# Moving the angle products, conv halos and constant columns of z from ScalarE to GpSimd, with new instruction orders on every engine

## What was changed

`angles`, `halo`, `z_const` and `z_h0` leave ScalarE's list and stand in GpSimd's. The angle products of a block, four ScalarE instructions of 128 columns, become one GpSimd product of 512 columns; multiplications by zero become memsets. The waits on them move to new semaphores. The lists of TensorE, ScalarE, VectorE, GpSimd and SyncE are put into new orders for the first stage.

```diff
-        KWA, FCA, BDA = sig("kwa"), sig("fca"), sig("bda")
+        KWA, FCA, BDA, ANP = (sig(n) for n in ("kwa", "fca", "bda", "anp"))
+        HAP, ZHP = sig("hap"), sig("zhp")
...
-                    e.wait_ge(*ZHA(("h", j)))
+                    e.wait_ge(*ZHP(("h", j)))
                     if j < 2:
-                        e.wait_ge(*ZHA(("c", j)))
+                        e.wait_ge(*ZHP(("c", j)))
...
             tr(0, 4)
+            tr(0, 5)
             u(0, 0)
+            u(2, 0)
             u(1, 0)
-            tr(0, 5)
-            u(2, 0)
+            u(3, 0)
             tr(0, 6)
             tr(0, 7)
-            u(3, 0)
+            tr(0, 8)
+            u(2, 1)
+            u(1, 1)
+            tr(0, 9)
             u(0, 1)
-            tr(0, 8)
-            tr(0, 9)
-            u(1, 1)
             tr(0, 10)
             u(3, 1)
-            u(2, 1)
+            tr(0, 11)
+            tr(0, 12)
             u(0, 2)
-            tr(0, 11)
+            tr(0, 13)
+            u(2, 2)
+            tr(0, 14)
             u(1, 2)
-            u(2, 2)
-            tr(0, 12)
-            tr(0, 13)
             u(3, 2)
-            tr(0, 14)
             tr(0, 15)
+            u(0, 3)
+            u(3, 3)
             tr(0, 16)
-            u(0, 3)
+            u(1, 3)
             u(2, 3)
-            u(1, 3)
-            u(3, 3)
             u(0, 4)
...
             ends(3)
             y_out(2, 0)
             y_out(2, 1)
+            bm(2, 0)
             y_out(2, 2)
-            bm(2, 0)
             bm(2, 1)
             y_out(2, 3)
             bm(2, 2)
             bm(2, 3)
+            bm(2, 4)
             y_out(3, 0)
-            bm(2, 4)
+            bm(3, 0)
+            ends_sample()
+            bm(3, 1)
             y_out(3, 1)
-            bm(3, 0)
-            bm(3, 1)
+            bm(3, 2)
             y_out(3, 2)
-            ends_sample()
-            bm(3, 2)
             bm(3, 3)
             y_out(3, 3)
             bm(3, 4)
...
-            def angles(j):
-                if j == 0:
-                    e.wait_ge(*PV("F16"))
-                if j >= 2:
-                    e.wait_ge(*LV(("sm", j - 2)))
-                for k in range(4):
-                    pr = 4 * j + k
-                    e.activation(out=SIN[j % 2][:, k, :], in_=IOTA, func=AF.Copy, scale=F16[:, pr:pr + 1]).then_inc(
-                        TBA.sem, TBA.up(("a", j, k)))
...
-            def halo(j):
-                v = VX[j % 2]
-                if j == 0:
-                    e.wait_ge(*LDCC(0))
-                e.wait_ge(*VXV((j, 4)))
-                e.copy(out=v[:, 0:2, 1:NCP], in_=v[:, 8:10, NH1:NC_ - 1]).then_inc(HAL.sem, HAL.up(("f", j)))
-                e.copy(out=v[:, 0:2, NH1:NC_], in_=v[:, 8:10, 0:NCP]).then_inc(HAL.sem, HAL.up(("s", j)))
-                e.mul(out=v[:, 0:2, 0:1], in_=PARA[:, 0:2].unsqueeze(2), mul=0.0).then_inc(HAL.sem, HAL.up(("z", j)))
-                e.copy(out=v[:, 0:2, NCP:NH1], in_=CCH[:, j, :, :]).then_inc(HAL.sem, HAL.up(("c", j)))
-                e.copy(out=OSC[:, j, :, 1:1 + NSB], in_=v[:, 8:10, NCP:NH1]).then_inc(HAL.sem, HAL.up(("os", j)))
-                e.copy(out=OSC[:, j, :, 0:1], in_=v[:, 8:10, NC_ - 1:NC_]).then_inc(HAL.sem, HAL.up(("o", j)))
...
-            def z_const(i):
-                e.wait_ge(*BTP((0, 1, 3)))
-                e.mul(out=ZR[i][:, :, :, 0:1], in_=PARA[:, 0:8].rearrange("p (a b c) -> p a b c", a=2, b=4),
-                      mul=0.0).then_inc(ZHA.sem, ZHA.up(("c", i)))
-
-            def z_h0(j):
-                if j >= 2:
-                    e.wait_ge(*YP((j - 2, 3)))
-                else:
-                    e.wait_ge(*LDH0(0))
-                    e.wait_ge(*BTP((0, 1, 3)))
-                e.copy(out=ZR[j % 2][:, :, :, NCP:NH1], in_=H0[:, :, 4 * j:4 * j + 4, :]).then_inc(
-                    ZHA.sem, ZHA.up(("h", j)))
...
             exps()
+            sq0(0)
             powers()
-            sq0(0)
             sq0(1)
...
-                e.wait_ge(*TBA(("a", j, 3)))
+                e.wait_ge(*ANP(j))
...
-                    e.wait_ge(*HAL(("o", j - 2)))
+                    e.wait_ge(*HAP(("o", j - 2)))
...
-                    e.wait_ge(*HAL(("c", j)))
+                    e.wait_ge(*HAP(("c", j)))
...
+            xn0(0, 2)
             b_bar()
-            xn0(0, 2)
+            xt(0, 1)
             xn0(2, 2)
-            pb3()
-            xt(0, 1)
+            pb1()
             xt(0, 3)
             xn0(4, 2)
-            turn(0)
             pb0()
-            xt(0, 5)
-            pb1()
             xn0(6, 2)
             pb2()
+            xt(0, 5)
             xn0(8, 2)
             xt(0, 7)
+            tb0()
+            pb3()
+            xn0(10, 2)
             xt(0, 9)
-            xn0(10, 2)
-            tb0()
+            turn(0)
+            xn0(12, 2)
+            xt(0, 11)
+            xn0(14, 2)
+            xt(0, 13)
             tb1()
-            xt(0, 11)
-            xn0(12, 2)
-            xn0(14, 2)
+            unturn(0)
+            turn(1)
+            xt(0, 15)
             xn0(16, 1)
-            xt(0, 13)
-            xt(0, 15)
             b8(0)
-            unturn(0)
-            b8(1)
             far_half(0)
             clr0()
+            b8(1)
             far_half(1)
-            clp()
             vx(0, 0)
             vx(0, 1)
...
+            scan_part(2, 4)
             vx(3, 2)
-            scan_part(2, 4)
+            vx(3, 3)
             scan_part(3, 0)
-            vx(3, 3)
+            mix(2, 0)
+            vx(3, 4)
             scan_part(3, 1)
-            vx(3, 4)
-            taps(2, 0)
             scan_part(3, 2)
-            mix(2, 0)
             scan_part(3, 3)
             scan_part(3, 4)
             mix(2, 1)
             mix(2, 2)
-            taps(3, 1)
             mix(2, 3)
             mix(2, 4)
+            taps(3, 1)
             taps(3, 0)
             mix(3, 0)
             mix(3, 1)
+            zn()
             mix(3, 2)
             mix(3, 3)
-            zn()
             mix(3, 4)
...
+            def angles(j):
+                if j == 0:
+                    e.wait_ge(*PV("F16"))
+                if j < 2:
+                    e.wait_ge(*LDPA(0))
+                else:
+                    e.wait_ge(*LV(("sm", j - 2)))
+                j4 = slice(4 * j, 4 * j + 4)
+                e.tensor_tensor(out=t3(SIN[j % 2]), in0=IOTA.unsqueeze(1).to_broadcast([128, 4, NCP]),
+                                in1=F16[:, j4].unsqueeze(2).to_broadcast([128, 4, NCP]), op=MUL).then_inc(
+                    ANP.sem, ANP.up(j))
+
+            def halo(j):
+                v = VX[j % 2]
+                if j == 0:
+                    e.wait_ge(*LDCC(0))
+                e.wait_ge(*VXV((j, 4)))
+                e.tensor_copy(out=v[:, 0:2, 1:NCP], in_=v[:, 8:10, NH1:NC_ - 1]).then_inc(HAP.sem, HAP.up(("f", j)))
+                e.tensor_copy(out=v[:, 0:2, NH1:NC_], in_=v[:, 8:10, 0:NCP]).then_inc(HAP.sem, HAP.up(("s", j)))
+                e.memset(v[:, 0:2, 0:1], 0.0).then_inc(HAP.sem, HAP.up(("z", j)))
+                e.tensor_copy(out=v[:, 0:2, NCP:NH1], in_=CCH[:, j, :, :]).then_inc(HAP.sem, HAP.up(("c", j)))
+                e.tensor_copy(out=OSC[:, j, :, 1:1 + NSB], in_=v[:, 8:10, NCP:NH1]).then_inc(HAP.sem, HAP.up(("os", j)))
+                e.tensor_copy(out=OSC[:, j, :, 0:1], in_=v[:, 8:10, NC_ - 1:NC_]).then_inc(HAP.sem, HAP.up(("o", j)))
+
+            def z_const(i):
+                e.wait_ge(*BTP((0, 1, 3)))
+                e.memset(ZR[i][:, :, :, 0:1], 0.0).then_inc(ZHP.sem, ZHP.up(("c", i)))
+
+            def z_h0(j):
+                if j >= 2:
+                    e.wait_ge(*YP((j - 2, 3)))
+                else:
+                    e.wait_ge(*LDH0(0))
+                    e.wait_ge(*BTP((0, 1, 3)))
+                e.tensor_copy(out=ZR[j % 2][:, :, :, NCP:NH1], in_=H0[:, :, 4 * j:4 * j + 4, :]).then_inc(
+                    ZHP.sem, ZHP.up(("h", j)))
...
             ident()
+            angles(0)
+            angles(1)
             load_win(0)
             load_win(1)
             load_win(2)
...
             near_b(0)
             load_win(4)
             bd_zero()
+            load_win(5)
+            load_win(6)
             near_b(1)
-            load_win(5)
+            load_win(7)
+            halo(0)
             kw0()
-            load_win(6)
-            load_win(7)
+            load_win(8)
+            z_h0(0)
             near_c(0)
-            load_win(8)
+            load_win(9)
+            near_c(1)
+            z_const(0)
+            z_const(1)
             samples(0)
-            near_c(1)
-            load_win(9)
+            far_c(0)
+            load_win(10)
+            far_c(1)
+            angles(2)
+            far_c(2)
+            last_state(0)
+            halo(1)
+            load_win(11)
+            far_c(3)
             samples(1)
-            load_win(10)
-            far_c(0)
-            load_win(11)
```

(205 more changed lines are left out.)

75 lines of the change are left out of this document (29 added, 46 removed).

## What the kernel has to compute

```python
def short_conv_group(b_g, c_g, xc, conv_past, conv_w):
    L = xc.shape[1]
    v = c_g * xc
    v_ext = jnp.concatenate([conv_past.astype(v.dtype), v], axis=1)
    conv = sum(conv_w[k] * v_ext[:, k:k + L] for k in range(CONV_W))
    return b_g * conv, v_ext[:, L:]
...
def s5_group(u, h0_re, h0_im, lam_re, lam_im, log_dt, b_re, b_im, c_re, c_im, d_skip, w_glu, b_glu):
    f32 = jnp.float32
    bsz, L, _ = u.shape
    uf = u.astype(f32).reshape(bsz, L, N_GROUPS, SSM_H)
    lam = lax.complex(lam_re.astype(f32), lam_im.astype(f32))
    dt = jnp.exp(log_dt.astype(f32))[:, None]
    lam_bar = jnp.exp(lam * dt)
    b_mat = lax.complex(b_re.astype(f32), b_im.astype(f32))
    b_bar = ((lam_bar - 1.0) / lam)[..., None] * b_mat
    c_mat = lax.complex(c_re.astype(f32), c_im.astype(f32))
    bu = jnp.einsum('gph,blgh->blgp', b_bar, uf.astype(jnp.complex64))
    h0 = lax.complex(h0_re.astype(f32), h0_im.astype(f32))
    bu = bu.at[:, 0].add(lam_bar * h0)
    a = jnp.broadcast_to(lam_bar, bu.shape)
    _, h = lax.associative_scan(_ssm_combine, (a, bu), axis=1)
    y = jnp.einsum('ghp,blgp->blgh', c_mat, h).real + d_skip.astype(f32).reshape(N_GROUPS, SSM_H) * uf
    z = jax.nn.gelu(y.reshape(bsz, L, W_SSM))
    gate = jax.nn.sigmoid(z @ w_glu.astype(f32) + b_glu.astype(f32))
    out = (z * gate).astype(u.dtype)
    h_last = h[:, -1]
    return out, jnp.real(h_last).astype(h0_re.dtype), jnp.imag(h_last).astype(h0_re.dtype)
...
def hybrid_layer(x, conv_past, h_re, h_im, norm_mix, w_in, conv_w, lam_re, lam_im, log_dt,
                 b_re, b_im, c_re, c_im, d_skip, w_glu, b_glu, w_out,
                 norm_ffn, w_gate, w_up, w_down):
    xn = rms_norm(x, norm_mix)
    proj = xn @ w_in
    b_g, c_g, xc, u = jnp.split(proj, [W_CONV, 2 * W_CONV, 3 * W_CONV], axis=-1)
    conv_out, conv_new = short_conv_group(b_g, c_g, xc, conv_past, conv_w)
    ssm_out, hr, hi = s5_group(u, h_re, h_im, lam_re, lam_im, log_dt, b_re, b_im,
                               c_re, c_im, d_skip, w_glu, b_glu)
    x = x + jnp.concatenate([conv_out, ssm_out], axis=-1) @ w_out
    hn = rms_norm(x, norm_ffn)
    x = x + (jax.nn.silu(hn @ w_gate) * (hn @ w_up)) @ w_down
    return x, conv_new, hr, hi
```

## Baseline

| | |
|---|---|
| median of 3 runs | 783.92 us (782.98 to 915.61) |
| the profiled execution | 787.15 us, span of its slowest core 785.6 us |
| TensorE busy | 736.3 us, 94% of the span |
| VectorE busy | 339.3 us |
| ScalarE busy | 274.8 us |
| GpSimd busy | 75.1 us |
| chain that ended last | TensorE 91%, VectorE 3%, DMA 2% |
| granted TensorE clock, mean per core | 0.984 to 0.989 |

### One profiled run, no edit

One profiled execution on the slowest core, in us unless ns is written; L12 is line 12 of the kernel. 1 busy time (PEld: TensorE's weight loads), 2 busy tenths in 40 slices (PEclk: granted clock), 3 DMA queues, 4 the chain that ended last, 5 costly groups with the idle time before them and its releaser, 6 DMA issues.

```text
span 785.6 us, 12615 instructions; the slowest of 8 cores (775.4 to 785.6 us)
## 1 busy us (share of the span) xinstructions
PE 736.3 (94%) x4434; PEld 385.1 (49%) x4434; DVE 339.3 (43%) x526; ACT 274.8 (35%) x599; POOL 75.1 (10%) x114
## 2 busy tenths in 40 slices
PE   0689999989699999999999999999999999999997
PEld 0355565545345555555555555555555444444444
DVE  4899867899148883221221221221221132233323
ACT  5779888663164443111111111111111021111112
POOL 1022235124000001000000000000000000000000
PEclk9999999998889999999999999999999999999999
DMA  8914486448767875224224224224220233333322
GB/s 240 274 59 139 73 170 98 92 93 157 168 223 253 261 203 111 46 41 76 45 41 79 44 41 79 43 41 81 41 40 1 108 107 108 108 108 107 108 81 81
DMA packets 41518, 83.83 MB, mean 107 GB/s; under 512 B 3952, under 2 KB 20336, under 8 KB 41456
## 3 DMA queue, kind: packets, MB, share of 16 engines
q1 hardware_dynamic: 30656, 58.49, 23.7%
q0 software_dynamic: 10368, 24.12, 19.0%
q10 hardware_dynamic: 432, 0.41, 0.2%
HBM read 84.10 MB, written 23.02 MB: 136 GB/s over the span
## 4 chain that ended last, share of the span: by engine, by line
PE 91%; DVE 3%; DMA 2%; issue 2%; ACT 1%; DVEq 0%; SPq 0%; ACTq 0%
PE PSUM L469 41%; PE PSUM L483 19%; PE PSUM L311 15%; PE PSUM L454 8%; PE PSUM L291 2%; PE PSUM L443 1%; PE PSUM L617 1%; DVE XN L1075 1%; DMA z_s<-UG 1%; DMA PART<-parb 1%; PE PSUM L412 1%; PE PSUM L354 1%; DMA MIX<-z_s 1%; PE PSUM L370 1%; PE PSUM L406 0%
## 5 line engine op out<-in xcount | busy, mean ns | idle before, releaser
L469 PE MATMUL PSUM<-XT,WGU 128*128 128x436 bf16 (+1 forms) x1760 | 324.0, 347 | 0.0
L469 PEld LDWEIGHTS PSUM<-XT,WGU 128*128 128x128 bf16 x1760 | 171.8, 98 | 151.2
L1211 DVE TENSOR_TENSOR ACT<-PSUM,SIL 128x436 bf16<-128x436 f32 (+1 forms) x110 | 67.2, 611 | 252.6 <-PE PSUM L469 252.3
L483 PE MATMUL PSUM<-WD,ACT 128*128 128x512 bf16 x704 | 152.1, 379 | 1.0 <-DVE ACT L1211 1.0
L998 ACT ACTIVATE SIL<-PSUM 128x436 f32<-128x436 f32 (+1 forms) x110 | 58.6, 532 | 259.0 <-PE PSUM L469 258.9
L311 PE MATMUL PSUM<-XT,WIN 128*128 128x436 bf16 (+1 forms) x640 | 130.1, 363 | 0.1
L483 PEld LDWEIGHTS PSUM<-WD,ACT 128*128 128x128 bf16 x704 | 68.8, 98 | 84.3 <-issue 1.4
L311 PEld LDWEIGHTS PSUM<-XT,WIN 128*128 128x128 bf16 x640 | 63.1, 101 | 58.5 <-issue 7.3
L623 ACT ACTIVATE JNK<-X1R 128x1024 bf16<-128x1024 f32 x16 | 16.9, 1057 | 130.5 <-DVE X1R L1452 130.5
L454 PE MATMUL PSUM<-WOUT,MIX 128*128 128x512 bf16 x272 | 61.6, 382 | 0.0
L1452 DVE TENSOR_TENSOR X1R<-PSUM,X1R 128x512 f32<-128x512 f32 x32 | 22.1, 691 | 79.8 <-PE PSUM L483 79.8
(11 more groups left out here) (164 smaller groups left out, 505.5 us busy)
## 6 DMA issues: line engine op xcount, KB each, us to landing
WGU<-wgu POOLq DMA_DIRECT2D x22, 512.0 KB, 5.1
XR<-x SPq DMA_DIRECT2D x17, 512.0 KB, 12.8
X<-x SPq DMA_DIRECT2D x17, 512.0 KB, 5.8
x_s<-X SPq DMA_DIRECT2D x17, 512.0 KB, 3.5
X1R<-x_s SPq DMA_DIRECT2D x17, 512.0 KB, 4.2
y<-YO SPq DMA_DIRECT2D x16, 512.0 KB, 2.9
WD<-wd POOLq DMA_DIRECT2D x22, 256.0 KB, 5.9
WIN<-win POOLq DMA_DIRECT2D x16, 256.0 KB, 5.4
```

Of the source, the lines that this page charges most:

```text
L469: mm = e.matmul(PSUM[:, b, 0:hi - lo], lhsT=WGU[f % 3][:, gi, k, :], rhs=XT[:, k, lo:hi], start=(k == 0), stop=(k == 7))
L483: mm = e.matmul(PSUM[:, b, :], lhsT=ACT_[f][:, t * 128:(t + 1) * 128], rhs=WD[f][:, half * 512:(half + 1) * 512], start=(f == 0), stop=(f ...
L1211: e.tensor_tensor(out=ACT_[f][:, lo:hi], in0=PSUM[:, b, 0:hi - lo], in1=SIL[(5 * f + q) % 2][:, 0:hi - lo], op=MUL).then_inc(ACV.sem, ACV. ...
```

## A guess before measuring

TensorE was taken as the bound, busy 736.3 of 785.6 us, so only its idle time could be given back. Sum: 783.9 - 2 - 4 + 2 = 780 us, between 773 and 789.

## Timing with the edit

The kernel now needs 0.55% less time.

The changed kernel takes 779.0 us (median of 6 runs, 778.4 to 780.77), the kernel before 783.2 us beside it. The ratio is 0.9945, with a 95% interval of 0.9934 to 0.9957: a gain of 4.2 us by the medians. The profiled execution took 779.8 us, its slowest core (6) 778.2 us. Most kernels here have some slow runs, up to 925 us, in which the cores of one die or both show a lower granted clock (0.81 to 0.87 in one of 923.92 us); the ratios and their intervals leave them out, while the medians do not.

A forecast was written before the change was run, and what follows sets the result against it.

The forecast's parts named there:

- The start: At the kernel's start: TensorE can start about 2 us sooner, the first normalisation no longer standing behind six b_bar products.
- The other waits for normalised tiles: TensorE, first stage: of the other 10.5 us behind normalised tiles, some 4 us come back.
- New waits on VectorE: Slices after the last tile's transpose, VectorE over 90% busy: part returns as waits for its products, about 2 us.
- The transfer of z: End of the first stage: TensorE's wait behind the last transfer of z stays at 6 us.
- The move off ScalarE: Some 14 us of angle products, halo copies and z columns leave ScalarE; by itself worth next to nothing.
- The sizes: Some 14 us removed from ScalarE; on GpSimd, four angle products at about 1.4 us each, halos perhaps 1.5 us each.
- The way to the other side: halo(3) behind the output weight load stops TensorE; with a delayed halo(1), 4 to 8 us come back, kernel 788 us.

## Afterwards

### Why the prediction was right, and which of its terms were not

The prediction said 780 us, and the kernel took 779.0 us; it forecast 4 us of gain, and 4.2 us were measured. The sum came out, but several terms were wrong and cancelled.

**The main cause.** TensorE starts 3.1 us sooner, because x is loaded first and the first normalisation no longer stands behind the b_bar products, and the new lists of the tile phase, while the 17 tiles are normalised and transposed, keep that lead. TensorE's tile transposes stand ahead of its blocks of u, so VectorE, which normalises all 17 tiles, waits 0.0 us for TensorE where it waited 3.7 us before, and two more blocks of u run ahead of the last transpose. The products for the tables (`k_table`), the first milestone behind the tile phase, begin 3.4 us sooner (95.1 to 91.7 us), which is most of the 4.2 us. Neither part does it alone: with only the first steps changed the kernel took 782.25 us instead of 782.77 us (ratio 0.9989), and with only them put back in the changed kernel 782.53 us (0.9992), though there TensorE started 1.1 us later than in the kernel before. With the first steps and the tile phase together, and nothing else, it took 780.35 us against 782.79 us (0.9964), about two thirds of the gain. With the first steps and one transpose moved ahead of two blocks of u, VectorE's wait behind these two blocks was gone and the tables began 1.9 us sooner than with the first steps alone, but 781.53 us (0.9982) is not told apart from either neighbour.

**The start, forecast at 2 us: right in kind, too small.** It was 3.1 us as a median over the cores. The b_bar products account for 2.4 us of it on the cores of the two pages, where six products of 0.42 us had stood ahead of the first normalisation. The rest comes from ahead of them: VectorE's first instruction, which waits for the small parameter load on another queue, came at 6.3 instead of 7.1 us (medians); it is 6.1 to 6.4 us in the kernels that issue the load of x first, and 6.8 to 7.1 us in the three others.

**The other waits for normalised tiles, forecast to fall by 4 us: wrong.** On the slowest cores they fell from 10.5 to 8.7 us, and a new wait of 2.4 us for ScalarE came beside them, so no idle time came back there. The step that failed is the premise under it, that all the first stage can give back is TensorE's idle time. Over the whole kernel TensorE's idle time was 49.3 us before and 49.7 us after on the slowest cores.

**What stood in its place: shorter busy time, by the granted clock, which the prediction left out.** On cores 0 to 3 the last `y_out` ends 3.0 us sooner as a mean. The start gives 3.0 us, waits behind it take back 3.2 us, and TensorE is busy 3.2 us less for the same work. In the first 240 us it lost 7.5 us at half the clock before and 3.2 us after (mean of eight cores); between 20 and 80 us it was 1.9 us and then 0.0 us. Sixteen matmuls of 436 columns took 5.58 us mostly at half the clock and 3.12 us at the full one. In the kernel before, the granted clock of core 4 was 0.77 of full speed from 180 to 190 us, in a stretch at half the clock that began 0.9 us after a wait of 2.0 us. The Trainium skill, page "TensorE: Matmul & The Clock Gate", section "Part 1: The HAM clock gate", says that the array runs at 1.2 GHz after it has been idle and at 2.4 GHz when busy; the trace agrees in that the lower level came behind a wait. That the clock is part of the gain rests on all eight kernels showing it by their orders, and not on a run that changed the clock alone; which of the waits brings the clock down is not shown. Less time at half the clock is not enough either: the changed kernel with its first steps put back lost only 3.2 us of it, and gained 0.6 us by the ratio.

**New waits on VectorE, forecast at 2 us: 3 us.** They went from 3.5 to 6.5 us. The prediction's reason, that VectorE is over 90% busy in the slices behind the tile phase, held for part of them only: its digits there are 9, then 8, 6, 7, 8, and 9 again from 157 us on.

**The transfer of z, forecast to stay at 6 us: right,** at 7.0 us; the other cores show 3.9 to 6.4 us.

**The move off ScalarE, forecast to be worth next to nothing: wrong, both ways.** By itself it made the kernel 1.6 us slower (ratio 1.0020). On the core whose profile was read, the first two angle products fell on two products of VectorE, which took 0.97 and 1.09 us instead of 0.44 us, right ahead of the first normalisation, and TensorE started 0.9 us later (median). The Trainium skill, page "SBUF — State Buffer", section "SBUF: two separate sides", says that a VectorE operation with two inputs in SBUF and a GpSimd operation that reads SBUF exclude each other, the later one being blocked; the trace agrees. In the new orders GpSimd's two products do not wait for a load on most cores: on core 6 they run from 10.25 to 12.24 us, while VectorE waits for ScalarE until 12.29 us, and on all eight cores VectorE's two products take 0.44 us. There the move is worth 1.4 us by the medians, 2.2 us by the ratios: 780.38 us without it (0.9973) and 779.0 us with it (0.9945). The traces show 0.9 us of that: with the angle products on ScalarE, four of them (1.28 us) stand ahead of a square root, VectorE waits 0.8 us or more for it on every core (a wait that the changed kernel does not have there), and the last tile and the tables come 0.9 us later. The rest is not settled.

**The sizes.** Some 14 us of instructions were to leave ScalarE; its busy time fell by 10.6 us. The angle products on GpSimd were forecast at 1.4 us and took 1.02, 1.02, 3.24 and 1.05 us; a halo, forecast at 1.5 us, took 2.0 us as a mean, the sum of the means of its six instructions.

**The way to the other side did not open.** This was the chain by which a late `halo(3)`, behind a weight load, would stop TensorE for 4 to 8 us. `halo(3)` did run last, behind the weight loads, and VectorE waited 0.8 us for it; TensorE then waited 1.6 us for VectorE's mix products and 0.8 us for the sample states. The start was worth 1.1 us more than forecast, VectorE's products cost 1 us more, the 4 us of other tile waits did not come back, and the shorter busy time, left out, gave some 3 us: the sum came out as much by luck as by reading.

The last third of the gain, beyond the first steps and the tile phase, goes with the move and not with the later lists. All the new orders without the move gave no more than the first steps and the tile phase alone (0.9973 against 0.9964, intervals that overlap), and the tables began at 92.6 and 93.0 us; with the move they begin at 91.7 us. Between the tables and the last `y_out` the new orders are neutral, 101.0 us against 100.5 us with the old ones: as means over the cores TensorE waits 0.8 us more there and is busy 0.4 us less.

### What to carry to other kernels

An earlier start is worth only what the next engine's list can carry on: look for the first wait behind it, here a copy on VectorE behind two blocks of TensorE, and move that together with the start. Count TensorE's stages by milestones and by granted clock as well as by waits, since its idle time may stay the same while its busy time falls. Look at every core's clock before comparing two profiles: in the profiled execution of the kernel before, one die lost 3.4 us in stretches at 0.81 that the other die did not have. When work goes to GpSimd, place it where VectorE waits, not merely where GpSimd is free; and ask of what leaves an engine what stood right behind it there.

### What the runs showed of the hardware

- A GpSimd product of 128x512 took 1.02 us beside an idle VectorE and 3.24 us when it began 0.14 us after a VectorE multiply-add of 2.47 us on SBUF; a VectorE product of 128x272 took 0.44 us alone and up to 1.28 us beside GpSimd's. The two engines stop each other, and each can be the one that pays.
- The same idle time can go with different losses at the lower clock: the kernel before and after have 49.3 and 49.7 us of idle time on their slowest cores, and 7.5 and 3.2 us lost at half the clock in the first 240 us. The cause of the difference is not isolated.
- With all eight cores in dense matmuls, the mean granted clock of every core was 0.984 to 0.996 in the profiled executions of the two kernels.
- In the same two executions cores 4 to 7 had stretches of 4 to 8 us at a granted clock of 0.81, three before and one after, while cores 0 to 3 had none. From 74 to 79 us of the kernel before TensorE was busy throughout, so no wait stood behind it.
